# Value heads of a hybrid attention trunk: projecting all tokens, or mixing turned tokens and multiplying by the value weights afterwards

### What is the reference?

```python
mv = hn @ w_in[:, ML values]      # 768 tokens x 768, 4 heads of 192 (mLSTM, bidirectional)
nv = hn @ w_in[:, NA values]      # 768 tokens x 512, 4 heads of 128 (neighbourhood attention)
ml_h = weights_h(q, k, gates) @ mv_h          # weights: own tokens x 768, both directions joined
ml   = ml_h * sigmoid(hn @ w_o)
na_h = softmax(q_h @ k_h.T * scale + bias_h) @ nv_h
mla  = softmax(q @ c_kv.T ...) @ c_kv @ w_uv  # 6 heads, in latent form before and after
out  = concatenate([mla, ml, na]) @ w_out     # then residual, FFN
```

### What does the change do?

The value projection is left out, with its copies, its store to DRAM and its load. In its place: (1) after the projections the normed tokens are turned once from features to tokens, by products with an identity, high and low part summed in PSUM (`turn_tokens`, 16 x 6 x 2 products); (2) the turned tokens are mixed with the weights of four heads together, in float32 (`mix_tokens`, 16 feature tiles x 6 key tiles for each of the two groups of heads); (3) the mixed tokens are multiplied by the value weights of each head, in float32, summed over the 16 feature tiles (`mix_values`). Neighbourhood attention now comes first, among the `turn_tokens`; the chains of mLSTM are placed between the products of its group, those of MLA between the products of the mLSTM group. The projection stage has 58 slots and 40 of the 64 adaLN rows in all; the other 24 rows are reduced in the attention stage. The value weights are loaded by ScalarE's queue in 24 pieces, through two or three places.

```diff
-    for kind, first, units, parts in (("shared", FIRST_T, SHARED, SH_Q), ("value", 0, N_VAL, VA_Q)):
...
+    for wide in range(WIDE_SLOTS):
+        if wide < WIDE_SLOTS - SH_Q:
+            for _ in range(3 - wide % 2):
+                u, q = divmod(own, UQ)
+                slots.append(("own", u, q, q == UQ - 1))
+                own += 1
+        a, j = divmod(wide, SH_Q)
+        slots.append(("shared", FIRST_T + a, j, j == SH_Q - 1))
...
+ADA_AT = [n for n, slot in enumerate(PROJ) if slot[0] == "shared" for _ in range(2)]
...
+UNITS = [("na", h) for h in range(NA_H)] + [("ml", h) for h in range(ML_H)] + [("mla", h) for h in range(PACKS)]
+ML_SCORES, SUMS_TURN, SUMS_PICK = (1, 8, 10, 12), 4, 6
+ML_TURNS = (9, 11, 13, 15)
+Q_AT, NA_OUT_AT, QA_AT, KVT_AT, PACK_AT, Z_AT, HEADS_AT = KT, KT + 1, KT + 2, KT + 3, KT + 5, KT + 11, KT + 13
...
-                    for kk in range(VA_K):
-                        k = VA_K * j + kk
-                        for i in range(KEYT):
-                            c0 = i * P if i < LATT else C_CTX + (i - LATT) * P
-                            for n, (xt, wt) in enumerate(parts((x_hi, x_lo), w)):
-                                ins = mm(ps[:, b + i // 2, (i % 2) * VW:(i % 2 + 1) * VW], xt[:, k, c0:c0 + P], wt[:, kk, :], ...)
...
+            def turn_tokens(k):
+                b = 4 + 2 * (k % 2)
...
+                for i in range(KEYT):
+                    c0 = i * P if i < LATT else C_CTX + (i - LATT) * P
+                    to = ps[:, b + i // 4, i % 4 * P:(i % 4 + 1) * P]
+                    mm(to, x_hi[:, k, c0:c0 + P], ident_r[:, :], start=True, stop=False)
+                    ins = mm(to, x_lo[:, k, c0:c0 + P], ident_r[:, :], start=False, stop=True)
+                ins.then_inc(xt_done, 1)
...
+            def mix_tokens(n):
+                g, k = divmod(n, KT)
+                if n == 0:
+                    pe.wait_ge(t_ok, NA_H)
+                    pe.wait_ge(xt_act, KT // 2)
+                    pe.wait_ge(xt_dve, KT // 2)
+                if n == KT:
+                    pe.wait_ge(t_ok, U_MLA)
+                if n >= 2:
+                    pe.wait_ge(tok_ok, n - 1)
+                for i in range(KEYT):
+                    ins = mm(ps[:, 4 + n % 2, 0:GROUP], hn[:, k, i * P:(i + 1) * P], heads_turned[g][:, i, :], start=(i == 0), stop=(i == KEYT - 1))
+                ins.then_inc(tok_done, 1)
...
+            def mix_values(n):
+                g, k = divmod(n, KT)
+                c = k // KQ if g == 0 else NA_SLOTS + k
+                pe.wait_ge(*values_loaded(c))
+                values = value_place(c)
+                pe.wait_ge(tok_ok, n + 1)
...
+                for h in range(NA_H):
+                    tokens = z[:, n % 2, h * EXT:(h + 1) * EXT]
+                    if g == 0:
+                        ins = mm(ps[0:EXT, 6, h * NA_D:(h + 1) * NA_D], tokens, values[:, at_h], ...)
+                    else:
+                        ins = mm(ps[0:EXT, 6 + h // 2, at_h], tokens, values[:, h * ML_D:(h + 1) * ML_D], ...)
+                ins.then_inc(v_used, 1)
...
+            for k in range(6):
+                turn_tokens(k)
+            scores(0)
+            turn_tokens(6)
+            scores(1)
...
+            for n in range(2 * KT):
+                mix_tokens(n)
+                if n in ML_SCORES:
+                    scores(U_ML + ML_SCORES.index(n))
+                if n == SUMS_TURN:
+                    turn_sums()
...
+                if n in ML_TURNS:
+                    turn(U_ML + ML_TURNS.index(n))
+                if n == Q_AT:
+                    queries()
+                    swap_key_pairs()
+                if n == NA_OUT_AT:
+                    turn_heads(0)
+                if n == QA_AT:
+                    latent_queries()
...
+                if PACK_AT <= n < PACK_AT + PACKS:
+                    scores(U_MLA + n - PACK_AT)
+                if PACK_AT < n <= PACK_AT + PACKS:
+                    turn(U_MLA + n - PACK_AT - 1)
+                if n == Z_AT:
+                    mix_latents()
+                if n == HEADS_AT:
+                    mla_heads()
+                if n >= 1:
+                    mix_values(n - 1)
+            mix_values(2 * KT - 1)
...
+                    if u == 0 and q == 1:
+                        turn_heads(1)
```

On VectorE the rows of `ada` lie between the steps of the chains:

```diff
+            for u in range(U_ML, U_MLA):
+                weigh_ml(u)
+                if u < U_MLA - 1:
+                    ada(t)
+                    ada(t + 1)
+                    t += 2
...
+            load_values(0)
+            load_values(1)
+            c = 2
+            for n in range(2 * KT):
+                act.wait_ge(tok_done, n + 1)
+                if n >= 2:
+                    act.wait_ge(v_used, n - 1)
+                while c < NA_SLOTS + KT and values_used(value_before(c)) <= n - 1:
+                    load_values(c)
+                    c += 1
+                go(z[:, n % 2, :], ps[:, 4 + n % 2, 0:GROUP], ACT.Copy).then_inc(tok_ok, 1)
```

More of the change, by code:

```diff
@@ L80 @@
 SPLIT_U = OUT_U + UP_U
-SH_Q, VA_Q = KT * P // SLOT, KT * VW // SLOT
-SH_K, VA_K = KT // SH_Q, KT // VA_Q
+SH_Q = KT * P // SLOT
+SH_K = KT // SH_Q
+WIDE_SLOTS = SH_Q * (SHARED - FIRST_T)
 HEAD_Q = UQ + 1
 def projection_slots():
-    slots, own, wide = [], 0, 0
-    for kind, first, units, parts in (("shared", FIRST_T, SHARED, SH_Q), ("value", 0, N_VAL, VA_Q)):
[L96 to L104, removed]
+    slots, own = [], 0
+    for wide in range(WIDE_SLOTS):
[6 more added lines that the diff above has]
+        slots.append(("shared", FIRST_T + a, j, j == SH_Q - 1))
+    assert own == OWN_U * UQ
     return slots
@@ L113 @@
 LAST_TURN = max(n for n, slot in enumerate(PROJ) if slot[0] == "own") + 2
-OWN_EARLY = sum(slot[0] == "own" and slot[1] >= 1 and slot[2] == TURN_J
-                for slot in PROJ[:next(n for n, slot in enumerate(PROJ) if slot[0] == "value")])
-assert OWN_EARLY == 2 and LAST_TURN < len(PROJ) - 2 and N_VAL % 2 == 1
+assert PROJ[LAST_TURN][:3] == ("shared", SHARED - 1, 0)
 SPLITS = FIRST_U + len(PROJ)
-FREE_STEPS = [n for n, (kind, a, j, last) in enumerate(PROJ) if (kind, a) != ("value", N_VAL - 1) and not (kind == "shared" and last and a >= S_MK)]
 ADA_FIRST = 4
-ADA_AT = [n for n, (kind, a, j, last) in enumerate(PROJ) if kind != "own" and (kind, a) != ("value", N_VAL - 1)
-          for _ in range(2 if n in FREE_STEPS else 1)][0:ADA2 - ADA_FIRST]
-assert ADA_FIRST + len(ADA_AT) == ADA2
+ADA_AT = [n for n, slot in enumerate(PROJ) if slot[0] == "shared" for _ in range(2)]
+ADA_MID = ADA_FIRST + len(ADA_AT)
 T_PROJ = ADA_U * HEAD_Q
@@ new lines, in _ @@
+            sp.wait_ge(pl_ok, SPLITS)
+            sp.dma_start(row_mask[GATE_AT:GATE_AT + DIRS, :], A["row_mask"]).then_inc(side_ld, 16)
+            sp.wait_ge(own_turn, OWN_U)
+            sp.dma_start(ml_mask[:, :, :], A["ml_mask"]).then_inc(ml_ld, 16)
+            sp.wait_ge(p_used, SPLITS)
+            for s in range(2):
+                sp.wait_ge(key_st[s], 16 * N_NK // 2)
+            sp.dma_start(nk[:, :, :], keys_d[N_MK:].rearrange("m p t -> p m t")).then_inc(nk_ld, 16)
+            sp.dma_start(na_p[:, :, :], A["na_bias"]).then_inc(na_ld, 16)
@@ new lines, in _ @@
+            for s in range(2):
+                sp.wait_ge(key_st[s], 16 * (N_MK + N_NK) // 2)
+            sp.wait_ge(xt_done, 13)
+            sp.dma_start(mk[:, :, :], keys_d[0:N_MK].rearrange("m p t -> p m t")).then_inc(mk_ld, 16)
+            sp.wait_ge(t_done, NA_H)
+            sp.wait_ge(s_done, NA_H)
+            sp.dma_start(w_uq[:, :, :], A["w_uq"].rearrange("(k p) n -> p k n", p=P)).then_inc(uq_ld, 16)
+            sp.dma_start(w_uk[:, :, :], A["w_uk"]).then_inc(uk_ld, 16)
+            sp.wait_ge(row_ok, 1)
@@ new lines, in _ @@
+            for n in range(LATE):
+                if n == 0:
+                    sp.wait_ge(qa_done, 1)
+                elif LATE_H <= n < LATE_H + LATE_A or n >= LATE_H + LATE_A + LATE_L + 1:
+                    s = n - LATE_H - (0 if n < LATE_H + LATE_A else LATE_L + 1)
+                    last_k = min(KT, -(-(s + 1) * SLOT // COLS))
+                    sp.wait_ge(tok_done, KT + last_k)
+                elif n == LATE_H + LATE_A:
+                    sp.wait_ge(ada_ok, ADA2)
+                elif n == LATE_H + LATE_A + 1:
+                    sp.wait_ge(s_done, U)
+                    sp.wait_ge(kvt_done, 3)
+                sp.dma_start(slot(T_OUT + n), A["stream"][T_OUT + n]).then_inc(loaded(T_OUT + n)[0], 16)
@@ new lines, in queries @@
+            def queries():
+                pe.wait_ge(uq_ld, 16)
+                pe.wait_ge(lat_ok, 2)
+                pe.wait_ge(s_dve, U_MLA - 1)
+                for h in range(MLA_H):
+                    for k in range(N_QL):
+                        mm(ps[:, 0, h * EXT:(h + 1) * EXT], w_uq[:, k, h * NOPE:(h + 1) * NOPE], ql[:, k, :],
+                           start=(k == 0), stop=(k == N_QL - 1))
+                for h in range(MLA_H):
+                    c = MLA_H * NOPE + h * ROPE
```

(121 more changed lines are left out.)

751 lines of the change are left out of this document (335 added, 416 removed).

### What does the profiler show before the change?

How to read it: one execution, slowest core, us unless ns; L and a number is a source line. 1 busy time by engine, 2 the same in 40 slices (tenths; PEclk the granted TensorE clock), 3 DMA queues, 4 the chain that set the end, 5 groups by cost and what they waited for, 6 DMA issues and landing times.

```text
span 1198.7 us, 16265 instructions; the slowest of 8 cores (1180.0 to 1198.7 us)
## 1 busy us (share of the span) xinstructions
PE 1065.1 (89%) x5608; PEld 745.5 (62%) x5608; DVE 699.0 (58%) x931; ACT 470.8 (39%) x626; POOL 51.8 (4%) x98
## 2 busy tenths in 40 slices
PE   3488879899999899999987888979999999999976
PEld 0166657678888799999984546645555555553312
DVE  2444446864665756575463335878988889880001
ACT  2322233323223222122313025758778787860000
POOL 3000001000000001010010000000000000000000
PEclk9588988898988888888987997889989999998998
DMA  9999858798587699998249416989999999999995
GB/s 270 337 283 316 293 208 265 275 303 297 189 284 281 236 324 305 283 330 285 84 118 319 163 71 224 337 300 323 323 330 333 326 331 332 335 329 335 335 327 215
DMA packets 85148, 334.26 MB, mean 279 GB/s; under 512 B 9415, under 2 KB 13335, under 8 KB 76617
## 3 DMA queue, kind: packets, MB, share of 16 engines
q1 hardware_dynamic: 66861, 242.90, 60.7%
q0 software_dynamic: 12688, 82.47, 20.7%
q10 hardware_dynamic: 5520, 7.87, 1.8%
HBM read 324.79 MB, written 8.41 MB: 278 GB/s over the span
## 4 chain that ended last, share of the span: by engine, by line
PE 68%; DVE 12%; DMA 7%; issue 5%; ACT 4%; SPq 3%; DVEq 0%; ACTq 0%; POOLq 0%
PE ps L944 19%; PE ps L741 14%; PE ps L705 8%; PE ps L610 5%; PE ps L991 4%; PE ps L706 4%; PE ps L716 4%; DVE ffn_work L1616 3%; PE ps L612 2%; ACT ffn_work L1007 2%; DVE weight_low L1579 2%; PE ps L566 2%; DMA normed<-in_xT 2%; DMA spare_ring<-in_stream 2%; SPq L464 1%
## 5 line engine op out<-in xcount | busy, mean ns | idle before, releaser
L1006 ACT ACTIVATE projection_high<-weight_ring 128x1024 fp32r<-128x1024 f32 x78 | 81.3, 1056 | 214.0 <-PE ps L741 98.5
L1351 DVE TENSOR_TENSOR projection_low<-weight_ring,projection_high 128x1024 fp32r<-128x1024 f32 x78 | 94.0, 1222 | 120.9 <-ACT projection_high L1006 120.7
L944 PE MATMUL ps<-weight_high,ffn_in_high 128*66 128x512 f32 x352 | 144.9, 412 | 18.4 <-DVE weight_low L1579 11.8
L741 PE MATMUL ps<-projection_high,normed_high 128*128 128x256 f32 x480 | 143.2, 298 | 3.9 <-DVE key_stage L1396 3.9
L944 PE MATMUL ps<-weight_low,ffn_in_high 128*66 128x512 f32 x352 | 143.4, 407 | 0.0
L944 PE MATMUL ps<-weight_high,ffn_in_low 128*66 128x512 f32 x352 | 143.3, 407 | 0.0
L741 PE MATMUL ps<-projection_low,normed_high 128*128 128x256 f32 x480 | 142.8, 297 | 0.0
L741 PE MATMUL ps<-projection_high,normed_low 128*128 128x256 f32 x480 | 142.7, 297 | 0.0
L1579 DVE TENSOR_TENSOR weight_low<-late_ring,weight_high 128x1024 fp32r<-128x1024 f32 x87 | 104.4, 1221 | 16.2 <-ACT weight_high L1006 15.4
L741 PEld LDWEIGHTS ps<-projection_high,normed_high 128*128 128x128 f32 x480 | 100.7, 210 | 6.3 <-issue 5.1
L741 PEld LDWEIGHTS ps<-projection_low,normed_high 128*128 128x128 f32 x480 | 100.7, 210 | 0.5
(11 more groups left out here) (289 smaller groups left out, 1908.7 us busy)
## 6 DMA issues: line engine op xcount, KB each, us to landing
weight_ring<-in_stream SPq DMA_DIRECT2D x173, 512.0 KB, 8.9
late_ring<-in_stream SPq DMA_DIRECT2D x123, 512.0 KB, 8.9
ada_ring<-in_ada_rest POOLq DMA_DIRECT2D x43, 1024.0 KB, 8.3
spare_ring<-in_stream SPq DMA_DIRECT2D x57, 512.0 KB, 9.2
ada_third<-in_ada_rest POOLq DMA_DIRECT2D x21, 1024.0 KB, 9.4
probs_ring<-in_stream SPq DMA_DIRECT2D x39, 512.0 KB, 9.3
hidden_ring<-in_stream SPq DMA_DIRECT2D x26, 512.0 KB, 9.9
head_ring<-in_stream SPq DMA_DIRECT2D x20, 512.0 KB, 12.0
```

Source lines behind the costliest of these rows:

```text
L741: ins = mm(ps[:, b + i // 2, (i % 2) * VW:(i % 2 + 1) * VW], xt[:, k, c0:c0 + P], wt[:, kk, :], start=(k == 0 and n == 0 and i % 2 == 0), ...
L944: ins = mm(ps[0:EXT, u % 2, :], t[:, k, :], w[:, kk, :], start=(k == 0 and i == 0), stop=(k == KT - 1 and i == 2))
L1006: return nc.scalar.activation(to, frm, func, scale=scale, **more)
L1351: tt(p_lo[:, g % SPLIT_B, :], raw(g), p_hi[:, g % SPLIT_B, :].bitcast(F32), ALU.subtract).then_inc(pl_ok, 1)
```

### What were the times without the change?

| | us |
|---|---|
| median of three runs | 1179.27 |
| lowest, highest | 1178.99, 1188.21 |
| span of the profiled execution (slowest core, core 3) | 1198.7 |
| spans of its eight cores | 1180.0 to 1198.7 |

### What did the forecast say?

TensorE was taken to bound the 540 us before the output product, DMA the some 460 us after. Summed 241 + 45 + 95 + 38 + 45 + 15 = 479 us, 60 us less: 1120 us, range 1085 to 1155.

### Did it help?

Run time went up by 3.4%.

The changed kernel took 1225.8 us (median of four runs, 1213.6 to 1259.0) against 1181.4 us before; the ratio is 1.034, 95% interval 1.025 to 1.043. It is slower by 3.4%, where 1120 us had been forecast. The ratios, and the times set side by side in the experiments, leave out executions in which the cores of one half of the chip ran longer at a lower granted clock. The profiled execution took 1221.8 us, its slowest core 1220.2 us. The profiled execution of before, 1198.7 us, was itself long for that kernel, so the two profiles are only 21.5 us apart and the run times about 40 us.

A forecast was written before the change was run, and what follows sets the result against it.

The forecast's parts named there:

- what is left of the projections: Projection stage: 428 us less 192 us for 20 value slots of 9.6 us leaves about 236 us.
- 5 us for DMA: Projection stage: slots and adaLN rows need some 205 us at 330 GB/s, close to the new length, so 5 us added.
- The projections: Projection stage after the change: about 236 us of remaining work plus 5 us for DMA, 241 us in the sum.
- The value products: Projection stage: removing 20 value slots, at 9.6 us for 72 products each, saves 192 us.
- the ring: Projection slots: three raw places with 8 us landing starve short own slots; five places shrink the stage 30 us or more.
- The mixing products: Attention stage: `mix_tokens` 88 us, 95 us at the lower clock of the value slots; `mix_values` 38 us.
- Turning with neighbourhood attention: Start of attention: 192 turning products between 13 and 47 us; with neighbourhood attention between them, 45 us.
- The rest of attention: Between the mixing products: about 45 us of TensorE work, most waiting hidden, plus 15 us of stalls.
- The last stage: From 738 us on: DMA moves about 330 GB/s in nearly every slice; some 460 us, stays as it is.
- the 60 us saved: First projection slot to output product: 479 us against 540 us, so 60 us less.
- The way to a slower kernel: Turning costs as transposes, attention waits another 55 us, projections held up 15 us: about 1192 us; slower, chance 0.08.
- its 15 us in the projections: Projection stage, in the case of about 1192 us: projections are held up 15 us by DMA.

### Why was the prediction wrong?

The forecast was 1120 us, 60 us faster; the kernel became 3.4% slower (ratio 1.034, 1.025 to 1.043). The step that failed is the one that sized what is left of the projections: 428 us less 192 us for 20 value slots of 9.6 us, "about 236 us", and 5 us for DMA. It had no term for TensorE waiting for VectorE. The stage took 281 us, and 56 us of it were such waits.

- **The cause of the slowdown is the order of VectorE's program.** VectorE splits each weight slot for TensorE and, in between, reduces adaLN rows and applies key taps to finished shared tiles. In the changed kernel it reduced two rows (4.5 us) between the key taps of a finished tile and the splits of the next own slots. TensorE had two split slots in hand, some 3 us of work, and they were used up when the taps began. Taps, rows and one split are 8.3 us, and TensorE stood idle for 8.25 us. With those rows moved ahead of the taps, where VectorE would otherwise wait, and nothing else changed, the ratio to the kernel before went from 1.034 to 1.000 (0.995 to 1.006). The four waits behind key taps fell from 32.3 to 13.1 us, and all waits for VectorE's splits from 56 to 29 us. In the kernel before, the rows stood behind the taps too and did little harm: it was one row there, not two, and behind the tile came a single own slot and then a shared slot of some 9 us or a value slot of 9.6 us. The change put a second row there and, behind four of the six tiles, three short own slots. How much each of the two did was not tested apart. On this the Trainium skill, "PSUM — Partial Sum Buffer", section "Engine vs sequencer instructions", says that the queues of ScalarE and VectorE are strictly first in, first out. By that rule a ready split cannot pass a row ahead of it, and the trace agrees: the three splits run back to back from 400.81 us, when the second row ends.
- **The projections: 241 us said, 281 us measured.** With the rows moved ahead of the taps, and all of them in place, the stage took 242 to 251 us on the four cores with a granted clock of 0.94 to 0.95, and 254 to 265 us on the four at 0.79 to 0.85. With the adaLN reductions shortened instead it took 252 us, with their loads cut as well 243 us. So about 241 us could be had, but with a program order that keeps TensorE fed, and at that clock. The 5 us for DMA were about right as a price of bandwidth alone (9 us by these runs).
- **The value products were not worth their 192 us by themselves.** With nearly all of them left out of the kernel before, and the loads and splits of all slots kept, TensorE's busy time in the stretch of the value slots fell from 211 to 64 us and the stretch only from 215 to 192 us; the kernel took 1165 us beside 1169 to 1179 us. The stretch also carried the loads and splits of 33 slots and the adaLN rows. A busy share of 98% said that TensorE ended each wait last, not that the time would go with the work. The change also took out the loads and splits of the 20 value slots, so this run does not size the changed stage; it shows that the forecast reached its 236 us without asking what else the stretch was waiting for.
- **More places for raw slots did not remove the slowdown.** Five instead of three left the ratio at 1.034 and the stage on the slowest core at 280 us, though ScalarE's waits for slots went away. On six cores the granted clock was lower in that run (0.77 to 0.79); two cores at 0.92 ended the stage 13 us or more ahead of every core of the changed kernel. So the ring has a share in the stage that this run could not price.
- **The mixing products: right.** `mix_tokens` was priced at 95 us; 16 steps at 2.67 us and 16 at 3.25 us are 95 us. `mix_values` was priced at 38 us; 16 steps at 0.87 us and 16 at 1.57 us are 39 us.
- **Turning with neighbourhood attention: 45 us said, 64 us measured.** TensorE waited 11.2 us for the copy of the first turned tile and was busy for 42 us. The wait is in part the same cause: four rows on VectorE stood ahead of work that ScalarE waited for (15.0 us), and ScalarE had to finish that and the last key tile before the copy; with the swap the wait was 5.7 us. The turning products lay between 13 and 47 us in the forecast. The first 24 started 0.11 us apart, at a granted clock of 1.00 (21 us for all 192); behind the wait they started 0.21 us apart, at 0.50 (40 us for all at that pace), nearly the 0.24 us of the transposes, which had been read at 0.50 too. With the swap this part still took 63 us on the slowest core.
- **The rest of attention: 45 us of work and 15 us of stalls said, 71 us measured.** The 32 mixing steps took 205 us, 71 us more than their mixing products. TensorE was idle for 5 us of them, so the stalls were sized too long and the work too short.
- **The last stage was said to stay as it is, and nearly did.** It took 472 us against 460 us. A new wait for the own tokens, loaded only when their place came free, stood in the chain with 4.8 us. With it moved, and most neighbourhood value loads left out, the kernel with the swap took 0.7% less.
- **The profile that the forecast was read from was long.** Its stages add up to 1198.7 us, on a core with a granted clock of 0.88, while the 60 us saved were taken from a median of 1179 us. On the chips of the experiments the same kernel took 1169 to 1182 us with 0.92 to 0.97 on its cores. So of the 100 us between 1120 us and the profiled 1220 us, stages explain 83 us (40 projections, 19 turning, 12 mixing steps, 12 last stage) and the base some 19 us (rounded terms). After the swap the stages were 48 us over the forecast (27, 18, 1 and 2 us), and that with the same base is why no gain was left.
- The way to a slower kernel had been named with 1192 us and a chance of 0.08. Its turning products at the cost of transposes came true behind the first wait. Its chains of attention were the smaller part of the loss, and its 15 us in the projections were put down to DMA, not to VectorE.

What stays open: the granted clock of the projections was 0.79 to 0.95 in different runs and cores, and how much of a run's gain or loss comes from it was not taken apart. With the swap the 16 mLSTM steps took 98 instead of 108 us and the last stage 462 instead of 472 us, both at a higher clock; whether that follows from the swap is not shown. On the chip where the swap was run, the kernel before was granted 0.92 to 0.97 and the kernel with the swap 0.90 to 0.94, at the same time.

### What carries over to other kernels?

Before taking the busy time of one engine out of a sum, ask what else runs under it. Totals are not enough: in the 281 us of the changed stage TensorE was busy for 226 us, VectorE for 160 us and the DMA engines for 0.68 of the time. What counted was the longest piece of a helper's program between two things that it hands to the main engine (8.3 us) against the work that the main engine had in hand (3 us). When slots become shorter, read again the order of each helper engine's program: whatever needs nothing from the main engine belongs ahead of a wait for it, and work that feeds it belongs directly behind. The cheapest test is to swap two steps with no work changed. And take a saving from the same execution that it was read from.

### What did the runs show of the hardware?

TensorE's granted clock in the projections did not simply follow its load. On the slowest core it was 0.90 with 226 us busy of 281, 0.79 with five raw places (243 of 280) and 0.81 after the swap (241 of 268). But with the adaLN reductions shortened, and with their loads cut too, it was 0.93 and 0.94 at a higher share (222 of 252 and 222 of 243). And in one execution after the swap four cores had 0.94 to 0.95 and the other four 0.79 to 0.85 in this stage, with the same program. The same products took 222 us at 0.94 and 243 us at 0.79, so idle time removed in a stage need not show there. What chose the clock is not shown. In the stretch where TensorE was left with 64 us of work in 192 us it was 0.54, near the lower of its two levels (1.2 of 2.4 GHz).

The price of a short product has to be read together with the clock of its moment. The float32r products with an identity, 128 columns each, started 0.11 us apart at a granted clock of 1.00, and 0.21 us apart behind an idle time of 11.2 us, at 0.50:

```profile
479.20:481.80 2.60, 2.60 (x26) 2.60 (x24) 2.18 (x10) 0.00 (x0) 0.32 (x1) 1.00 0.91 284
493.20:500.00 6.80, 4.79 (x22) 4.63 (x22) 4.48 (x5) 3.77 (x4) 1.05 (x2) 0.50 0.94 357
```

The products of 256 columns just before them took 0.12 us each, so half the columns saved next to nothing here.
